# A differential-attention stage: both maps' scores on the two row halves of TensorE, the combination of the maps one unit later

## What was changed

Each map's scores now read its own 64 rows of the queries and keys directly, and the four products of a unit are issued alternating between the maps, ahead of the transposes. They wait for both exponentials of the unit before. GpSimd's `stage_q` and its semaphore are gone. VectorE combines the maps of unit n-1 after the maxima of unit n. TensorE's loop over heads is written out; that of the other engines stays.

```diff
-            def scores(n, h, qt, m):
-                if m == 0:
-                    pe.wait_ge(q_staged, n + 1)
-                need(pe, exped[m], n)
-                mm(ps[:, 2 * m], qz[:, qt % 2, m], kT[:, at(h * NTOK, 512)], start=True, stop=True)
-                mm(ps[:, 2 * m + 1, 0:256], qz[:, qt % 2, m], kT[:, at(h * NTOK + 512, 256)],
-                   start=True, stop=True).then_inc(s_done[m], 1)
+            def scores(n, h, qt):
+                for m in range(2):
+                    need(pe, exped[m], n)
+                for k, width in enumerate((512, NTOK - 512)):
+                    for m in range(2):
+                        r = slice(64 * m, 64 * m + 64)
+                        last = mm(ps[:, 2 * m + k, 0:width], qT[r, h * NLAT + qt * P:h * NLAT + qt * P + P],
+                                  kT[r, h * NTOK + 512 * k:h * NTOK + 512 * k + width], start=True, stop=True)
+                        if k:
+                            last.then_inc(s_done[m], 1)
...
             def pe_unit(h, u):
                 n = h * NT + u
-                first = isinstance(h, int) and h == 0
-                scores(n, h, u, 0)
+                first = h == 0
+                scores(n, h, u)
                 if not first or u >= 2:
                     turn_probs(n - 2, (u - 2) % 4)
-                scores(n, h, u, 1)
                 if not first or u >= 3:
                     values(n - 3, h - (1 if u < 3 else 0), (u - 3) % 4)
...
-            for u in range(NT):
-                pe_unit(0, u)
-            with pe.Fori(1, HEADS) as h:
+            for h in range(HEADS):
                 for u in range(NT):
                     pe_unit(h, u)
...
             def dve_unit(h, u):
...
                     if m == 0 and (not first or u >= 2):
                         at_evac(n - 2, (u - 2) % 4)
-
+                if not first or u >= 1:
+                    combine(n - 1, (u - 1) % 4)
+
+            def combine(n, qt):
+                st = stat[:, qt]
                 dve.wait_ge(exped[0], n + 1)
                 dve.wait_ge(exped[1], n + 1)
...
-            def stage_q(n, h, qt):
-                need(pool, s_done[1], n - 1)
-                pool.tensor_tensor(qz[:, qt % 2], qT[:, at(h * NLAT + qt * P, P)].unsqueeze(1).broadcast_to([P, 2, P]),
-                                   const[:, C_MAP:C_MAP + 2].unsqueeze(2).broadcast_to([P, 2, P]), ALU.mult)\
-                    .then_inc(q_staged, 1)
```

More of the change, by code:

```diff
@@ L166, in build @@
         ropet = freg[:, 1024:1536].rearrange("p (t s d) -> p t s d", t=NT, s=2)
-        qz = freg[:, 0:512].rearrange("p (s m n) -> p s m n", s=2, m=2)
         onrm = freg[:, 512:768].rearrange("p (s n) -> p s n", s=2)
@@ L200, in build @@
         g_done, g_ready, fmix_done, fmix_ready = sem("g_done"), sem("g_ready"), sem("fmix_done"), sem("fmix_ready")
-        q_staged = sem("q_staged")
         s_done = [sem("s_done0"), sem("s_done1")]
@@ L1235, in dve_unit @@
                 first = isinstance(h, int) and h == 0
-                st = stat[:, u]
                 for m in range(2):
                     dve.wait_ge(s_done[m], n + 1)
-                    dve.tensor_reduce(st[:, m:m + 1], psf[:, 1024 * m:1024 * m + NTOK], AX, ALU.max, negate=True)\
+                    dve.tensor_reduce(stat[:, u, m:m + 1], psf[:, 1024 * m:1024 * m + NTOK], AX, ALU.max, negate=True)\
                        .then_inc(nmax[m], 1)
@@ L1247, in dve_unit @@
                 alink(dve.scalar_tensor_tensor(st[:, 6:7], st[:, 2:3], lam[:, 4:5], st[:, 5:6], ALU.mult, ALU.mult), n, 1)
-                dve.scalar_tensor_tensor(prob[:, u % 2, 0], prob[:, u % 2, 1], st[:, 6:7], prob[:, u % 2, 0],
+                dve.scalar_tensor_tensor(prob[:, qt % 2, 0], prob[:, qt % 2, 1], st[:, 6:7], prob[:, qt % 2, 0],
                                          ALU.mult, ALU.add).then_inc(combined, 1)
@@ L1256, in _ @@
                     dve_unit(h, u)
+            combine(UNITS - 1, NT - 1)
             steps[0] += N_LINK * UNITS
@@ L1576, in _, with pool_unit @@
             att0 = steps[0]
[L1577 to L1581, removed]
+            def pool_unit(h, u):
                 n = h * NT + u
                 first = isinstance(h, int) and h == 0
-                if not last:
-                    stage_q(n + 1, h + (1 if u == NT - 1 else 0), (u + 1) % NT)
                 if not first or u >= 3:
@@ L1590, in _ @@
                 pool_unit(0, u)
-            with pool.Fori(1, HEADS - 1) as h:
+            with pool.Fori(1, HEADS) as h:
                 for u in range(NT):
                     pool_unit(h, u)
-            for u in range(NT):
-                pool_unit(HEADS - 1, u, last=(u == NT - 1))
             o_rms_(UNITS - 3, 1)
```

## The computation

```python
def diff_attn_block(q, k, v, lam):
    s = jnp.einsum("bqhmd,bkhmd->bhmqk", q, k).astype(jnp.float32) * (DIFF_HEAD_DIM ** -0.5)
    p = jax.nn.softmax(s, axis=-1)
    a = p[:, :, 0] - lam * p[:, :, 1]          # two maps m, head dimension 64 each
    return jnp.einsum("bhqk,bkhe->bqhe", a.astype(v.dtype), v)
...
    ox = latent_diff_attention(qx, kx, vx, kc, vc, lam)   # 512 queries, 768 keys, 6 heads
    yx = jnp.concatenate([fourier_mix(fx, w_fourier[l]), diff_subln(ox, g_subln[l], lam_init)], axis=-1) @ w_out[l]
```

## Where the time went without the edit

| | before |
|---|---|
| time, median of 3 runs | 1205.64 us (1203.6 to 1209.56) |
| the profiled execution | 1202.44 us, span 1200.4 us |
| busy: PE / DVE / ACT / POOL | 1080.5 / 387.0 / 276.6 / 420.3 us |
| one unit of attention, from one to the next | 4.69 us (330.81 to 335.50) |
| six transposes of one unit, PE | 0.82 us (330.15 to 330.97) |
| second exponential (map 1) of the first and of the last unit starts | at 263.32 and at 370.79 us |
| granted TensorE clock from 252 to 372 us | 1.00 |

### Profiler output for the unedited kernel

One profiled execution on the slowest core, in us unless ns is written; L12 is line 12 of the kernel. 1 busy time (PEld: TensorE's weight loads), 2 busy tenths in 40 slices (PEclk: granted clock), 3 DMA queues, 4 the chain that ended last, 5 costly groups with the idle time before them and its releaser, 6 DMA issues.

```text
span 1200.4 us, 21596 instructions
## 1 busy us (share of the span) xinstructions
PE 1080.5 (90%) x6254; PEld 576.7 (48%) x6255; DVE 387.0 (32%) x974; ACT 276.6 (23%) x679; POOL 420.3 (35%) x476
## 2 busy tenths in 40 slices
PE   3799999989998998589999988999899989899683
PEld 3344444447776544345555544554455445455231
DVE  3221100027774234722223222222222322222356
ACT  3111000117774212011222211221122212121230
POOL 2011100003444021244555544555455545455300
PEclk9899999999999999799999999999999999999797
DMA  9931011163001201568999899899999999998195
GB/s 352 381 113 70 16 55 70 70 236 115 0 0 42 100 35 71 210 241 326 364 409 405 347 408 360 331 408 410 408 377 408 408 407 356 408 407 324 40 388 210
DMA packets 81501, 302.62 MB, mean 252 GB/s; under 512 B 16328, under 2 KB 16896, under 8 KB 64832
## 3 DMA queue, kind: packets, MB, share of 16 engines
q1 hardware_dynamic: 60272, 267.82, 56.8%
q0 software_dynamic: 17984, 33.63, 7.6%
q10 hardware_dynamic: 3216, 0.80, 0.3%
HBM read 291.66 MB, written 30.41 MB: 268 GB/s over the span
## 4 chain that ended last, share of the span: by engine, by line
PE 63%; DMA 12%; issue 8%; DVE 8%; SPq 6%; ACT 2%; POOL 1%; DVEq 0%; POOLq 0%; ACTq 0%
PE ps L1073 22%; PE ps L813 15%; PE ps L1102 11%; DMA hreg<-in_w_up 6%; PE ps L950 5%; DVE stat L1239 4%; DMA heap<-in_w_up 3%; DMA heap<-in_w_mod 2%; SPq L457 2%; PE ps L1091 2%; PE ps L761 1%; SPq L461 1%; PE ps L984 1%; PE ps L842 1%; PE ps L966 1%
## 5 line engine op out<-in xcount | busy, mean ns | idle before, releaser
L1073 PE MATMUL ps<-heap,sreg 128*64 128x256 f32 x2560 | 312.4, 387 | 17.2 <-DMA heap<-in_w_up 14.2
L1073 PEld LDWEIGHTS ps<-heap,sreg 128*64 128x64 f32 x2560 | 179.5, 138 | 145.3 <-issue 59.4
L1639 POOL DMA_INDIRECT hreg<-h_rows,take x168 | 170.3, 1014 | 63.7 <-issue 52.9
L1102 PE MATMUL ps<-heap,sreg 128*64 128x512 f32 x800 | 189.9, 596 | 0.5 <-ACT sreg L692 0.5
L1657 POOL DMA_INDIRECT y_rows<-freg,put x100 | 103.8, 1038 | 232.9 <-issue 226.3
L813 PE MATMUL ps<-heap,hreg 128*128 128x512 f32 x416 | 182.2, 592 | 2.3 <-DVE hreg L1198 2.3
L1475 DVE TENSOR_TENSOR sreg<-ps,grow 128x128 f32<-128x128 f32 x100 | 29.2, 292 | 432.1 <-ACT grow L705 432.1
L813 PEld LDWEIGHTS ps<-heap,hreg 128*128 128x128 f32 x416 | 77.3, 190 | 92.1 <-issue 91.1
L697 ACT ACTIVATE freg<-ps 128x512 f32<-128x512 f32 x100 | 59.7, 597 | 149.1 <-PE ps L1102 149.1
L1102 PEld LDWEIGHTS ps<-heap,sreg 128*64 128x64 f32 x800 | 57.4, 137 | 72.5 <-issue 58.2
L1466 DVE STREAM_TRANSPOSE sreg<-hreg 128x512 f32<-128x512 f32 x81 | 90.0, 1111 | 5.0 <-DMA hreg<-h_rows,take 4.2
(11 more groups left out here) (259 smaller groups left out, 983.1 us busy)
## 6 DMA issues: line engine op xcount, KB each, us to landing
heap<-in_w_down SPq DMA_DIRECT2D x63, 1024.0 KB, 14.3
heap<-in_w_gate SPq DMA_DIRECT2D x43, 1024.0 KB, 11.8
heap<-in_w_up SPq DMA_DIRECT2D x43, 1024.0 KB, 14.4
heap<-in_w_mod SPq DMA_DIRECT2D x12, 2048.0 KB, 11.9
hreg<-in_w_gate SPq DMA_DIRECT2D x20, 1024.0 KB
hreg<-in_w_up SPq DMA_DIRECT2D x20, 1024.0 KB
heap<-in_w_in SPq DMA_DIRECT2D x5, 2048.0 KB, 21.1
heap<-y_rows SPq DMA_DIRECT2D x5, 2048.0 KB, 19.2
```

Source lines behind the costliest of these rows:

```text
L1073: last = mm(pair(turnbuf(u))[64 * f:64 * f + 64], xgT[:, turnbuf(u), k], gu[:, :, k, P * f:P * f + P], start=(k == 0), stop=(k == KC - 1))
L1102: last = mm(ybank(turnbuf(u - 1))[64 * n:64 * n + 64], m[:, c], dn[:, c, n * 512:(n + 1) * 512], start=(c == 0), stop=(c == 1))
L1639: pool.indirect_dma_start(xg(u % U)[:, s * 256:s * 256 + 256], None, h2_dram.rearrange("r (q n) -> (r q) n", q=4), bass.IndirectOffsetOnAx ...
```

## Forecast, written ahead of the run

TensorE bounds attention at 4.69 us a unit before; afterwards a closed cycle of 5.0 to 5.4 us costs 6 to 14 us over 20 steady units, the first three changing under 1 us: 1215 us, range 1206 to 1228.

## Measured

The kernel now needs 0.71% more time.

The changed kernel takes 1214.08 us (median of 4 runs, 1212.93 to 1215.8) against 1204.74 us before (1203.6 to 1209.56): ratio 1.0071, 95% interval 1.004 to 1.0102. It is slower by 9.3 us, with an uncertainty of about 4 us. The profiled execution took 1215.8 us, span 1214.0 us; its span is 13.6 us longer than that of the profiled execution before, more than the medians differ.

A forecast was written before the change was run, and what follows sets the result against it.

The forecast's parts named there:

- TensorE is the bound before, and the row halves overlap after: Attention: TensorE has no gap at 4.69 us a unit; overlapping halves cut its work to about 3.4 us.
- the passes only stagger: Score matmuls: each product's second pass runs beside the other's first, scores end 0.4 us later, cycle 5.4 us; no chance given.
- The ring: Attention unit: both maps' scores wait for both exponentials of the unit before, a closed cycle of 4.9 to 5.0 us.
- ScalarE's path: Attention unit: transposes done 2.1 us after the start, then 0.64, 0.99, 1.08 and 0.2, giving 5.0 us.
- VectorE's (maximum, its eviction, maximum, exponential): Attention unit: scores 1.45, maximum 0.95, eviction 0.41, maximum 0.96, exponential 0.90 to 0.99, TensorE restart about 0.2: 4.9 us.
- The first three intervals: Start of the attention stage: the first three units change by under 1 us.
- The late combination and the dropped masking of the queries: Attention: both lie off the cycle from one unit's scores to the next; no size given.
- the twenty steady units: Attention after its start: 5.0 to 5.4 us a unit instead of 4.69 costs 6 to 14 us.
- If VectorE set the pace, 18 us would come back: Attention: VectorE's 3.9 us a unit sets the pace, 24 x 0.8 = 18 us back, 1187 us; no separate chance.
- The case for a gain: Whole kernel: faster by over 0.5%, chance 0.08; TensorE's work falls to about 3.4 us a unit.

The follow-up runs named there:

- the old order: Changed kernel, but with map 0's scores, the transposes, then map 1's scores, each map waiting for its own exponential: 1228.86 us, ratio 1.0168 to the kernel before.

## Afterwards

### Why the prediction was right, and where a step was off

The kernel became 9.3 us slower (1204.74 to 1214.08 us), and the main cause is the serial ring that the change closes. Before, one map's scores and the transposes ran while the other map's exponential did, and TensorE had no gap at 4.69 us a unit. After, both maps' scores wait for both exponentials of the unit before, since their PSUM banks exist once. The scores' time on TensorE fell from 2.56 to 1.56 us a unit, and the unit still grew to 4.91 us: the time moved into a wait for ScalarE. With both evictions of the transposed probabilities put behind the work that the next scores wait for, and no work removed, the unit took 4.57 us and the kernel 1207.66 us, level with the kernel before (1207.34 us on the same chip).

- *TensorE is the bound before, and the row halves overlap after.* Right. The eight passes take 1.56 us from the first start to the last result; the forecast had 1.45. The alternative in which the passes only stagger, with a ring of 5.4 us, did not come.
- *The ring (scores, transposes, ScalarE's eviction, both exponentials, next scores) is 5.0 us against 4.69.* Right in mechanism, 0.1 too long. Two terms were mis-sized against each other. The transposes end 2.36 us after the scores' start (331.85 to 334.21), not 2.1. ScalarE's part until TensorE restarts is 336.75 - 334.25 = 2.50 us, not 2.91: the first exponential starts 0.49 us after the eviction does, the second 0.88 after the first. The whole rows of 0.60 and 0.99 us had been added up, though successive rows of ScalarE overlap.
- *ScalarE's path is the longer one, VectorE's (maximum, its eviction, maximum, exponential) close behind at 4.9.* Right, and closer than forecast: its terms as written add up to 4.96. Moving ScalarE's eviction alone gave 4.89, VectorE's alone 4.91, both 4.57.
- *The first three intervals change by under 1 us.* Wrong. They grew by 3.6 us, from 13.78 to 17.42. TensorE was busy 3.2 of the first 10 us, then its granted clock was 0.66 and 0.71 over the next 10: part of the time it stood at 1.2 GHz instead of 2.4. With extra products in the gaps the clock stayed at 1.00, these intervals grew by only 0.6 us, and the kernel took 1209.34 us (1207.34 before the change on the same chip). The forecast priced the new gaps as waits alone, not as what they do to the clock.
- *The late combination and the dropped masking of the queries lie off the ring.* Right as far as shown. The late combination, with TensorE's loop written out and nothing else changed, gave a ratio of 1.0012 (0.9994 to 1.003) and 4.69 us a unit. The dropped masking had no run of its own; GpSimd stands nowhere in the ring of the trace.
- *The sum.* The forecast had 6 to 14 us for the twenty steady units and under 1 us for the first three. In the traces the steady units cost 4.5 us, less than the lower end, and the first three 3.6, of which 3.0 are the clock's. 1215 us lies close to the measured 1214.08 partly by luck, because these two errors offset each other.
- *If VectorE set the pace, 18 us would come back.* That did not come. The working was also off: 24 x 0.8 is 19, and VectorE's rows of one unit add up to 3.7 us, not 3.9.

The case for a gain was that TensorE, the full engine, needs 1.56 us for the scores instead of 2.56. It would have held if another engine's sum had set the pace; VectorE has 3.7 us a unit. It failed because with one set of banks the engines take turns. The Trainium skill's "TensorEngine Tiling (Array Packing)", section "PSUM Bottleneck", says that packing the array speeds up TensorE and not the draining of PSUM; the trace agrees: the scores went from 2.56 to 1.56 us, while the maxima that read their banks stayed at 0.95 us and the exponentials at 0.90. From the end of the scores to the next ones' start it was 3.34 us (333.41 to 336.75).

The attention stage is 8.1 us longer in the trace, the medians differ by 9.3 (about 4 us either way), and the two profiled spans by 13.6. Most of the rest lies behind the stage, 834.2 us against 829.6. A kernel with only the late combination and the loop written out, no slower than the one before, took 833.6 us there, so this looks like scatter of single traces with a low one before; no run looks into it. No run parts the merged waits from the row halves either: that the waits set the pace rests on the chain of the trace and on the moved evictions.

### What to carry to other kernels

Before work is taken off a full engine, add up the ring through every buffer that exists once, from the write to the write that may follow: when two waits are merged, what used to overlap is now in series. Then look at what stands in each engine's order between the ring's links; moving two evictions behind the exponentials and maxima gave 0.34 us a unit here, and either alone almost nothing, so equal paths must be shortened together. A stage's sparse first units can also cost TensorE's clock, and that is paid in the units after them.

### What the runs showed of the hardware

- Float32 products of 64 rows on the two row halves overlap fully when issued in turn: four products, eight passes, in 1.56 us, where one map's two products, four passes, take 1.55 us by themselves in the old order.
- A change between 64-row and 128-row products costs about 0.1 to 0.2 us of TensorE each time (1.48 instead of 1.29 us from a map's scores to the transposes, 0.80 instead of 0.66 from there to the next scores). With each map's scores between 128-row products (four such changes a unit) a unit took 5.42 us instead of 4.69; the changed order has two of them. The Trainium skill's "TensorEngine Tiling (Array Packing)", section "Key Properties", says that changing the tiling mode drains TensorE; the trace agrees: before, the weights of the transposes begin to load 0.37 us ahead of the last result of the scores (334.63 against 335.00), after the change only 0.08 us ahead of it (333.33 against 333.41).
- The granted clock fell at the start of the attention stage in all five traces with the 64-row products and sparse first units (to 0.66 in the changed kernel, where TensorE had worked 3.2 of the 10 us before), and stayed at 1.00 in the three in which TensorE had more to do there (before, extra products, late combination alone). The run with extra products has the 64-row ones too, so these do not lower the clock by themselves.
- The accumulator read of an exponential overlaps the next ScalarE instruction: the row of 0.20 us at the end of one exponential starts about 0.1 us before the next one does, so that exponentials of 0.89 us follow each other every 0.88 us.
